# Rows, hidden rows and gate maps of the expert blocks turned by VectorE in squares of 32; the token table repeated through memory

### Which function is being tuned?

```python
logits = h @ w_router + b_router;  top_v, top_e = top_k(logits, 4);  gate = softmax(top_v)
def expert_block(xblk, e):               # rows of h that chose expert e
    gu = xblk @ w_gate_up[e] + b_gate_up[e]          # 1024 -> 2048
    g, u = minimum(gu[:, :1024], 7.0), clip(gu[:, 1024:], -7.0, 7.0)
    hid = g * sigmoid(1.702 * g) * (u + 1.0)
    return hid @ w_down[e] + b_down[e]               # 1024 -> 1024
out = h2 summed over its four experts, each times its gate;  x = x + gate2 * out;  RMSNorm_final(x)
```

### What does the change do?

The rows of a block are no longer transposed by TensorE against an identity. VectorE's transpose turns every square of 32 by 32 of a 128 by 256 tile in its place. Since the four column groups lie in four quarters of the partitions, the columns are dealt to the groups in strips of 32 (group q has columns 128c + 32q to 128c + 32q + 31) instead of in runs of 256; gate_up, its bias and the gather read their moving operand in such strips. The gate map is built already turned by squares; for that each quarter needs the slots and gates of all 256 tokens, and the table of them (128 rows of 512 B) is written to the output's memory once and read back four times.

```diff
-        xT = mod[:, 8:10, :].rearrange("p i (q n) -> p i q n", q=NG)
+        xT = mod[:, 8:10, :].rearrange("p i (c n) -> p (i c) n", n=BM)
-        hidT = mod[:, 6:8, :].rearrange("p i (q n) -> p i q n", q=NG)
+        hidT = mod[:, 6:8, :].rearrange("p i (c n) -> p (i c) n", n=BM)
+        gate_map = selg.rearrange("p t (a j) -> p (t a) j", j=BM)
+        def in_squares(rows):
+            return rows.rearrange("p (c q n) -> p q c n", q=NG, n=BM)
# GpSimd, once
+            pool.wait_ge(ev("tokens_ready"), 2 * TILES)
+            kept_rows = out[0, KC:KC + NQ, :].rearrange("r (b n) -> (r b) n", n=4 * E)
+            pool.dma_start(kept_rows, slots_gates.rearrange("p e n -> p (e n)")).then_inc(tokens_stored, 16)
+            pool.wait_ge(tokens_stored, 16)
+            for q in range(NG):
+                pool.dma_start(tokens[q * QR:(q + 1) * QR, :, :, :].rearrange("p a e n -> p a (e n)"),
+                               kept_rows.rearrange("(a i) n -> i a n", a=NQT)).then_inc(tokens_in, 16)
# ScalarE, before the loop and in every pass
-            act.wait_ge(ev("xg_done"), 1)
-            act.activation(xe, banks[6][:, 0:HW], ACT.Copy).then_inc(ev("xe_ready"), 1)
-            act.wait_ge(ev("xt_done"), 1)
-            act.activation(xT..., banks[6][:, 0:KG * P], ACT.Copy).then_inc(ev("xT_ready"), 1)
...
-                act.wait_ge(ev("ht_done"), g + 1)
-                act.activation(hidT..., banks[7][:, 0:KG * P], ACT.Copy).then_inc(ev("hidT_ready"), 1)
-                act.wait_ge(ev("xt_done"), g + 2)
-                act.activation(xT..., banks[6][:, 0:KG * P], ACT.Copy).then_inc(ev("xT_ready"), 1)
# VectorE, before the loop
+            dve.wait_ge(ev("xg_done"), 1)
+            rows_T().then_inc(ev("xT_ready"), 1)      # dve.transpose(xT, banks[6][:, 0:HW])
# VectorE, in every pass
-                choose(at_now, slot_now, e_now).then_inc(ev("now_ready"), 1)
-                dve.wait_ge(ev("now_ready"), g + 1)
-                for t in range(TILES):
-                    last = dve.tensor_scalar(selg[:, t, :]..., iota_q, slot_now[:, t:t + 1], ..., ALU.is_equal, ALU.mult)
-                last.then_inc(ev("selg_ready"), 1)
...
+                dve.wait_ge(ev("hid_ready"), g + 1)
+                dve.transpose(hidT.rearrange("p c n -> p (c n)"), hid).then_inc(ev("hidT_ready"), 1)
                 dve.wait_ge(ev("xg_done"), g + 2)
-                dve.tensor_copy(xe, banks[6][:, 0:HW]).then_inc(ev("xe_ready"), 1)
+                rows_T().then_inc(ev("xT_ready"), 1)
+                dve.wait_ge(tokens_in, 16 * NG)
+                dve.tensor_scalar(now_slots..., of_now[:, :, 0:TILES], slot_base[...], None, ALU.subtract)
+                dve.tensor_copy(now_gates..., of_now[:, :, TILES:2 * TILES])
+                dve.tensor_tensor(gate_map, iota_q..., now_slots..., ALU.is_equal)      # 128 x 256
+                dve.tensor_tensor(gate_map, gate_map, now_gates..., ALU.mult)           # 128 x 256
                 dve.wait_ge(ev("comb_done"), g + 1)
-                dve.wait_ge(ev("gt_done"), g + 1)
-                dve.tensor_copy(gT, banks[5][:, 0:TILES * P]).then_inc(ev("gT_ready"), 1)
+                dve.transpose(gT, gate_map.rearrange("p b j -> p (b j)")).then_inc(ev("gT_ready"), 1)
# TensorE, in every pass
-                            last = pe.matmul(banks[4][q * BM:(q + 1) * BM, :], xT[:, k % KG, k // KG, :],
-                                             w[:, :, q * HW:(q + 1) * HW],
+                            last = pe.matmul(banks[4][q * BM:(q + 1) * BM, :], xT[:, k, :],
+                                             in_squares(w)[:, q],
...
-                    pe.wait_ge(ev("selg_ready"), g + 1)
-                    for t in range(TILES):
-                        last = pe.transpose(banks[5][:, t * P:(t + 1) * P], selg[:, t, :], ident[:, :])
-                    pe.wait_ge(ev("hid_ready"), g + 1)
-                    for i in range(KG):
-                        last = pe.transpose(banks[7][:, i * P:(i + 1) * P], hid[:, i * P:(i + 1) * P], ident[:, :])
-                    pe.wait_ge(ev("xe_ready"), g + 2)
-                    gather_T()
                     pe.wait_ge(ev("hidT_ready"), g + 1)
```

More of the change, by code:

```diff
@@ L38 @@
 HW = D // NG
-KG = HW // P
 QR = 32
@@ L51 @@
           "c_act_ready", "cmp_ready", "comb_done", "consts", "counters", "counts_ready", "crep_ready",
-          "down_used", "ex_ready", "exp_done", "g_ready", "gates_ready", "gt_done", "gT_ready",
-          "gu_used", "h2_ready", "heads_ready", "hid_ready", "hidT_ready", "hot_ready", "ht_done", "hT_parts",
+          "down_used", "ex_ready", "exp_done", "g_ready", "gates_ready", "gate_map_ready", "gT_ready",
+          "gu_used", "h2_ready", "heads_ready", "hid_ready", "hidT_ready", "hot_ready", "hT_parts",
           "mask_ready", "merged_ready", "mod_col_ready", "modT_done", "mT_parts", "negm_ready", "negtop_ready",
@@ L56 @@
           "rope_ready", "rows_made", "s_done", "sel_ready", "selg_ready", "sig_done", "sig_ready",
-          "slot_gate_ready", "slots_ready", "ssq_ready", "std_ready", "table_ready", "trig_ready", "u_gelu",
+          "slot_gate_ready", "slots_ready", "ssq_ready", "std_ready", "table_ready", "tokens_ready", "trig_ready", "u_gelu",
           "u_ready", "v_gelu", "var_ready", "vec_steps", "vn_ready", "vp_ready", "w_lower_dve", "w_lower_pool",
-          "w_upper_ready", "ws_masked", "x2_ready", "xe_ready", "xg_done", "xn_ready", "xt_done", "xT_ready",
+          "w_upper_ready", "ws_masked", "x2_ready", "xg_done", "xn_ready", "xT_ready",
           "y_out", "y_ready", "yaT_parts", "ybT_parts")
@@ L210, in bass_hybrid_layer @@
         selg = by_tile(cut(TILES * P))
+        gate_map = selg.rearrange("p t (a j) -> p (t a) j", j=BM)
         onehot = cut(BM // 2).bitcast(BF16)
-        xe = cut(HW)
         gT = cut(TILES * P)
@@ L219, in bass_hybrid_layer @@
         g_cap, g_sig, hid = cut(HW), cut(HW), cut(HW)
+        tokens_at = at[0]
+        tokens = cut(NQT * E * 4).rearrange("p (a e n) -> p a e n", a=NQT, e=E)
         assert at[0] <= 4 * D - FF // 2
-        at[0] = router_at
-        lg, lrep, mask, ex, dtmp = (by_tile(cut(TILES * E)) for _ in range(5))
+        behind, at[0] = at[0], router_at
+        lg, mask, dtmp = (by_tile(cut(TILES * E)) for _ in range(3))
         gates = selg[:, :, 0:E]
@@ L229, in bass_hybrid_layer @@
         key, least, moved, own = cut(E), cut(E), cut(E), cut(2 * E).rearrange("p (r e) -> p r e", r=2)
-        steps_at, one, few = cut(3 * GMAX).rearrange("p (r g) -> p r g", r=3), cut(1), cut(8)
+        one, few, ncol = cut(1), cut(8), cut(4)
+        assert at[0] <= tokens_at
+        at[0] = tokens_at
+        lrep, ex = (by_tile(cut(TILES * E)) for _ in range(2))
         logit_parts = cut(S)
-        ncol = cut(4)
+        assert at[0] <= behind
+        at[0] = behind
+        steps_at = cut(3 * GMAX).rearrange("p (r g) -> p r g", r=3)
+        now_slots, now_gates = cut(2 * NQT), cut(2 * NQT)
         assert at[0] <= 4 * D - FF // 2
@@ L285, in bass_hybrid_layer @@
         exp_bias_in = sem("exp_bias_in")
+        tokens_stored, tokens_in = sem("tokens_stored"), sem("tokens_in")
         ring_in = [sem(f"ring_in{i}") for i in range(RING + 1)]
@@ L736, in _ @@
             act.activation(gT, bank[:, 0:TILES * P], ACT.Copy).then_inc(ev("gT_ready"), 1)
-            act.wait_ge(ev("xg_done"), 1)
-            act.activation(xe, banks[6][:, 0:HW], ACT.Copy).then_inc(ev("xe_ready"), 1)
-            act.wait_ge(ev("xt_done"), 1)
-            act.activation(xT.rearrange("p i q n -> p (i q n)"), banks[6][:, 0:KG * P], ACT.Copy)\
-               .then_inc(ev("xT_ready"), 1)
             act.wait_ge(ev("table_ready"), 1)
@@ L748, in _ @@
                 act.activation(g_sig, g_cap, ACT.Sigmoid, scale=ALPHA).then_inc(ev("sig_ready"), 1)
-                act.wait_ge(ev("ht_done"), g + 1)
-                act.activation(hidT.rearrange("p i q n -> p (i q n)"), banks[7][:, 0:KG * P], ACT.Copy)\
-                   .then_inc(ev("hidT_ready"), 1)
-                act.wait_ge(ev("xt_done"), g + 2)
-                act.activation(xT.rearrange("p i q n -> p (i q n)"), banks[6][:, 0:KG * P], ACT.Copy)\
-                   .then_inc(ev("xT_ready"), 1)
             act.wait_ge(ev("acc_done"), 1)
@@ L1137, in _ @@
             for t in range(TILES):
-                dve.tensor_copy(slots_gates[:, :, 2 + t], gates[:, t, :])
+                dve.tensor_copy(slots_gates[:, :, 2 + t], gates[:, t, :]).then_inc(ev("tokens_ready"), 1)
             bank = z_wait(dve, "rank")
@@ L1174, in _, with rows_T @@
                .then_inc(ev("slots_ready"), 1)
+            def rows_T():
+                return dve.transpose(xT.rearrange("p c n -> p (c n)"), banks[6][:, 0:HW])
             def bias_map(g):
@@ L1186, in _ @@
                 link(dve.tensor_tensor(dtmp[:, t, :], dtmp[:, t, :], mask[:, t, :], ALU.mult))
-                link(dve.tensor_scalar(slots_gates[:, :, t], dtmp[:, t, :], -1.0, None, ALU.add))
```

(49 more changed lines are left out.)

### What did one profiled run look like?

How to read it: one execution, slowest core, us unless ns; L and a number is a source line. 1 busy time by engine, 2 the same in 40 slices (tenths; PEclk the granted TensorE clock), 3 DMA queues, 4 the chain that set the end, 5 groups by cost and what they waited for, 6 DMA issues and landing times.

```text
span 1307.0 us, 26543 instructions
## 1 busy us (share of the span) xinstructions
PE 1067.9 (82%) x10210; PEld 495.3 (38%) x10211; DVE 440.1 (34%) x1057; ACT 202.4 (15%) x376; POOL 93.2 (7%) x41
## 2 busy tenths in 40 slices
PE   3689999996999768675799999899776679966784
PEld 1457677883343213111244434343211124421231
DVE  1588588876332112111132322223211113211122
ACT  2112033133111101000021112021100001200011
POOL 0154344300000000000000000000000000000000
PEclk9799999996999769877999999999878879987887
DMA  8897865778999999999979999929999997999996
GB/s 305 254 336 260 312 229 213 218 291 324 384 415 416 416 418 417 417 418 416 416 292 417 417 416 418 417 99 399 416 417 417 418 417 301 417 418 416 417 417 262
DMA packets 113523, 473.22 MB, mean 362 GB/s; under 512 B 12832, under 2 KB 16800, under 8 KB 80544
## 3 DMA queue, kind: packets, MB, share of 16 engines
q1 hardware_dynamic: 110880, 469.03, 89.9%
q10 hardware_dynamic: 2560, 3.02, 0.9%
HBM read 470.98 MB, written 1.05 MB: 361 GB/s over the span
## 4 chain that ended last, share of the span: by engine, by line
PE 34%; SPq 30%; DMA 27%; issue 4%; DVE 3%; ACT 2%; POOL 1%; ACTq 0%; DVEq 0%
SPq L379 13%; SPq L373 12%; PE acc L1338 11%; DMA gate_up<-in_w_down_dram 10%; PE bank L1700 10%; DMA gate_up<-in_w_gate_up_dram 6%; PE bank L1735 5%; DMA down<-in_w_gate_up_dram 3%; DMA down<-in_w_down_dram 2%; DMA gate_up<-in_w_ada_dram 2%; DMA x_sb<-in_w_gate_up_dram 1%; PE acc L1663 1%; DMA room<-in_w_gate_up_dram 1%; PE bank L1645 1%; SPq L368 1%
## 5 line engine op out<-in xcount | busy, mean ns | idle before, releaser
L1700 PE MATMUL bank<-gate_up,mod 128*32 128x512 f32 x2512 | 345.7, 673 | 103.0 <-DMA gate_up<-in_w_gate_up_dram 84.3
L1700 PEld LDWEIGHTS bank<-gate_up,mod 128*32 128x32 f32 x2512 | 75.9, 115 | 313.5 <-DMA gate_up<-in_w_gate_up_dram 178.3
L1735 PE MATMUL bank<-gate_up,mod 128*32 128x256 f32 x2528 | 152.5, 385 | 29.4 <-DMA gate_up<-in_w_down_dram 25.9
L1338 PE MATMUL acc<-gate_up_r 128*128 128x512 f32 (+1 forms) x544 | 136.9, 397 | 15.7 <-DVE gate_up_r L777 12.2
L748 ACT ACTIVATE front<-front 128x256 f32<-128x256 f32 x50 | 20.8, 417 | 743.6 <-DVE front L1270 743.6
L1270 DVE TENSOR_SCALAR front<-bank 128x256 f32<-128x256 f32 x50 | 21.2, 425 | 325.1 <-PE bank L1700 325.1
L1338 PEld LDWEIGHTS acc<-gate_up_r 128*128 128x128 f32 x544 | 100.1, 192 | 44.1 <-issue 21.6
L1735 PEld LDWEIGHTS bank<-gate_up,mod 128*32 128x32 f32 x2528 | 75.5, 110 | 94.9 <-DMA gate_up<-in_w_down_dram 39.0
L1286 DVE TENSOR_TENSOR mod<-bank,mod 128x256 f32<-128x256 f32 x50 | 21.2, 425 | 244.4 <-PE bank L1735 244.4
L348 POOL TENSOR_TENSOR gate_up_r<-gate_up,gate_up_r 128x2048 fp32r<-128x2048 f32 (+1 forms) x14 | 88.7, 6339 | 116.6 <-DVE gate_up_r L777 116.6
L1700 PE MATMUL bank<-down,mod 128*32 128x512 f32 x448 | 62.6, 671 | 18.6 <-DMA down<-in_w_gate_up_dram 16.1
(11 more groups left out here) (303 smaller groups left out, 817.1 us busy)
## 6 DMA issues: line engine op xcount, KB each, us to landing
gate_up<-in_w_gate_up_dram SPq DMA_DIRECT2D x186, 1024.0 KB, 20.5
gate_up<-in_w_down_dram SPq DMA_DIRECT2D x96, 1024.0 KB, 23.8
down<-in_w_gate_up_dram SPq DMA_DIRECT2D x46, 1024.0 KB, 20.6
gate_up<-in_w_ada_dram SPq DMA_DIRECT2D x12, 2048.0 KB, 9.0
down<-in_w_down_dram SPq DMA_DIRECT2D x22, 1024.0 KB, 25.6
gate_up<-in_w_in_dram SPq DMA_DIRECT2D x10, 2048.0 KB, 14.2
x_sb<-in_w_gate_up_dram SPq DMA_DIRECT2D x12, 1024.0 KB, 21.7
room<-in_w_gate_up_dram SPq DMA_DIRECT2D x12, 1024.0 KB, 22.1
```

The source lines that it names most:

```text
L1338: last = pe.matmul(bank[:, 0:cols], lhsT[:, k, rows], w[:, k, 0:cols], start=(n == 0 and k == 0), stop=(n == 2 and k == KC - 1))
L1700: last = pe.matmul(banks[4][q * BM:(q + 1) * BM, :], xT[:, k % KG, k // KG, :], w[:, :, q * HW:(q + 1) * HW], start=(k == 0), stop=(k == K ...
L1735: last = pe.matmul(banks[7][q * BM:(q + 1) * BM, 0:HW], hidT[:, k % KG, k // KG, :], in_groups(w[:, k % 2, :])[:, q], start=(k == 0), stop ...
```

### What were the times without the change?

| what | value |
|---|---|
| time, median of 3 runs | 1309.48 us (1308.46 to 1310.32) |
| the profiled execution's own time | 1308.77 us |
| its span | 1307.0 us |
| TensorE busy | 1067.9 us (82%) |
| VectorE busy | 440.1 us (34%) |
| ScalarE busy | 202.4 us (15%) |
| moved by DMA | 473.22 MB, mean 362 GB/s |
| passes of the expert loop | 50 |
| the DMA queue waited for gate_up matmuls (L379 <- L1700) | 123.9 us in 11 waits, longest 47.0 us |

### Faster or slower?

The kernel needs nearly the same time, 0.44% less.

| what | before | after |
|---|---|---|
| time, median | 1308.72 us (6 runs, 1308.24 to 1310.32) | 1303.05 us (6 runs, 1301.05 to 1305.64) |
| ratio after to before | | 0.9956, 95% interval 0.9943 to 0.9969 |
| the profiled execution | 1308.77 us, span 1307.0 us | 1302.19 us, span 1300.4 us |

The change takes 5.7 us off, 0.44%. First the page after, engines and rate in 40 slices.

A forecast was written before the change was run, and what follows sets the result against it. The weight stream at 415 to 418 GB/s bounds the loop, except where slots stay taken; eight passes of 0.8 us (6.4), plus about 1 us at the start, less 0.5, take 7 us off 1309.5: 1302.5 us, range 1297.5 to 1308.5.

The forecast's parts named there:

- a sum of 7 us gained: Whole program: 8 x 0.8 = 6.4 us, plus about 1 us at the loop's start, less 0.5 us, off 1309.5 us.
- only passes between TensorE's last starvation and the next free slot count: Expert loop: a faster pass pays only where slots stay taken and the weight stream stops, eight passes of fifty.
- about 0.8 us is saved a pass: Between gate_up and down: one VectorE pass of 0.43 us replaces transposes and copies; down starts near 862.7 instead of 863.49 us.
- the forecast's strongest way to a loss: gate_up: strided 32-column strips take a fifth longer (1.4 us on 7.2), each pass 0.6 us longer, about 1314 us; slower 0.10.
- the rest of VectorE's new work falls behind: During down's 3.9 us: rows' transpose, two map operations and map's transpose, about 2 us, needed by no one before next combine.
- the table's trip through memory is in time: Loop's first pass: the table's trip adds some 0.3 MB and should land within that pass; the weight stream doesn't change.
- an eighth pass: At the loop's start: one pass counted beside three in the longest stretch and two each before 674 and 1103 us.
- 1 us more at the loop's start: Loop's start: about 1 us gained, where two ScalarE copies and the transposes go ahead of the first pass.
- 0.5 us for a later table: Deduction from the summed gain: 0.5 us lost for contention and a slightly later table.

### Why was the prediction right, and the term that was wrong?

The forecast was 1302.5 us from a sum of 7 us gained; 1303.05 us and 5.7 us were measured.

The main cause is the shorter way from gate_up to down: the period of a pass in which TensorE has all its weights fell from 13.88 to 13.04 us, and it counts seven times of fifty. Seven times 0.84 us is 5.9 us. Elsewhere the weight stream, unchanged at 416 to 418 GB/s, sets the time. The stream stands in three stretches, of two, three and two passes, in which one expert's blocks keep all slots taken. The table has six kernels, all in us. The queue's time is that from its last issue ahead of the first stretch to its first refill behind it; an opening pass is the first one of its stretch.

| kernel | a pass | queue, first stretch | opening pass, second | opening pass, third | time |
|---|---|---|---|---|---|
| the changed kernel | 13.04 | 31.22 | 13.03 | 14.59 | 1303.05 |
| gate map back on TensorE | 13.12 | 31.37 | 13.12 | 13.12 | 1300.51 |
| hidden rows back on TensorE and ScalarE | 13.67 | 32.45 | 14.34 | 13.67 | 1304.87 |
| hidden rows turned two more times on VectorE | 13.70 | 32.50 | 14.38 | 14.16 | 1307.48 |
| gathered rows and gate map back | 13.74 | 32.59 | 14.33 | 15.87 | 1308.08 |
| the kernel before | 13.88 | 32.84 | 15.60 | 13.88 | 1308.72 |

In the first stretch, which has no slow pass, the queue's time differs from the changed kernel's by twice the difference of a pass, within 0.06 us for every kernel, whatever work TensorE has. With the hidden rows turned two more times on VectorE, TensorE's work is the same and the queue waits 1.28 us longer for two passes of 0.66 us. That kernel took 1307.5 us, 4.4 us more; all fifty passes would have been 33 us.

- That only passes between TensorE's last starvation and the next free slot count: right, by that column and by the 4.4 us.
- That about 0.8 us is saved a pass by one VectorE operation of 0.43 us in place of transposes and copies: right, 0.84 us; the transpose took 0.45 us. It needed both chains to be cut. With gathered rows and gate map left on TensorE the hidden rows were ready as early, but TensorE transposed the gathered rows ahead of down, and the pass was 0.14 us shorter than before; with the hidden rows left there, 0.21 us. The Trainium skill, VectorE: DVE Perf Modes, The three transpose paths, says that VectorE turns only squares of 32 by 32, each by itself, where TensorE turns 128 by 128 at once. The result agrees as far as it goes: squares are enough here because blocks have 32 rows, and the strips in which gate_up then reads its weights cost nothing (7.27 us a pass before and after). With that the forecast's strongest way to a loss, a fifth more for strips, didn't come.
- That the rest of VectorE's new work falls behind and the table's trip through memory is in time: right. VectorE's waits name neither, and the map alone put back on TensorE left the period at 13.12 us.
- The failed term: an eighth pass and 1 us more at the loop's start, 1.8 us together, less 0.5 us for a later table. The loop's start gained nothing. There is no whole pass between the issue behind the finished table and the next refill, and that time is the same: 7.73 us before (323.70 to 331.43 us) and 7.74 us after (324.21 to 331.95 us), and 7.73 and 7.72 us in second profiles. The 1 us for two ScalarE copies and the transposes failed because another way was nearly as long. Before, the first gate_up followed ScalarE's copy of the turned rows, done at 323.87 us; after, it follows VectorE's work on the table, at 323.98 us, ahead of which the gathered rows' transpose (0.44 us) now stands. The weights that wait for the table are issued at 324.21 instead of 323.70 us: 0.34 us of that is there already at 318 us, and 0.17 us is new (0.18 us in the second profiles). With 7 x 0.84 and 0.2 us less for the later table the sum is 5.7 us.
- Terms that the sum didn't have: TensorE's clock and a late landing. Where TensorE has stood for weights just before a stretch opens, its first pass can run partly at the lower of its two levels: the 16 matmuls of a down piece take 1.93 us at 1.2 GHz and 1.07 us at 2.4 GHz. Before, the clock cost 1.7 us at 837 us, behind a wait of 2.95 us for a piece that landed 4.0 us after the one ahead, itself 1.6 us lost; both are gone after, and the second stretch gave 6.8 us instead of the 2.5 us of its three passes (1 us of that is not traced to a cause). After, the clock costs 2.4 us at 1065 us, where before the pass took its 13.88 us, and 0.8 us in the last combine (1.92 us against 1.15). The two slow openings came again in second profiles of both kernels. The Trainium skill, TensorE: Matmul & The Clock Gate, HAM oscillation — how this bites in real kernels, describes waits for DMA after which the next work starts at the low clock; the slow openings here agree with that, each behind waits for weights, though some openings behind such waits kept the high clock (after waits of 1.50 and 1.48 us in the changed kernel, at 833 us).

That the forecast came within 0.6 us is therefore in part luck. It had 1.5 us too much at the loop's start, and it left out terms of 4.3 us of gain and 3.2 us of loss that nearly cancel. The first profiles differ by 6.6 us and the second by 8.3 us, where the medians differ by 5.7 us. With the gate map alone back on TensorE both openings ran at full clock and the kernel took 1300.5 us, 2.5 us less than the changed one, though its pass is 0.08 us longer. That the clock is what it gained is read from its trace; it was not tried apart from everything else.

### What carries over to other kernels?

Where a stream of loads sets the time, count the passes in which the stream stands still and multiply what one pass gets shorter by that number; the fifty passes of a loop were worth seven here. To test such a count, read the queue from its last issue ahead of a standstill to its first refill: that showed 1.62 us for two passes of 0.84 us, clear of everything that moved the whole time. Take every chain off an in-order engine that stands ahead of the critical operation: one chain cut was worth 0.14 or 0.21 us a pass, both 0.84. Transposes that fit in a wait of TensorE are nearly free: the gate map's two cost 0.08 us of a pass, and with them, without the trip through memory, the kernel was the fastest of those run (1300.5 us), though for the sake of the clock, as far as its trace tells.

### What was not expected of the hardware?

VectorE turns squares of 128x256 float32 from PSUM (0.43 us) or SBUF (0.45 us) in the time of a copy (0.42 us), so turning in the eviction costs nothing over the eviction.

The lower clock fell on the same opening in both profiles of a kernel (at 837 us before, at 1065 us after). In the variants, with passes 0.1 to 0.8 us shorter than before, it fell on one, both or neither of the two openings, at 1.3 to 3.0 us a time with the down piece ahead. In a kernel that waits for loads this moves the time by as much as half of this change's effect (3.0 of 5.7 us), and a comparison of variants that differ by less than about 3 us says little on the operation that was changed.
